# Splitting six units of an input projection in halves of the features, and running the first halves among the units of the modulation

## What was changed

Six of the eight gate units, in the new order u0 u1, v0 v1, v2 v3, are packed in pairs: one load (`"l"`) holds the first eight feature blocks of two units, another (`"h"`) the last eight. The first halves run between modulation units 8 to 15. ScalarE copies their sums in f32 to `PARTIAL`, in the place of blocks of `XT`; VectorE adds the second halves to them (`hi_add`), and the gelu reads the sum from SBUF. u2 and u3 follow as whole units. `W0` is gone, its load is one of the ring. The bias table `biasP` and the copies of `S1` are made behind the gate's normalisation, whose two parts (`gate_sum`, `gate_value`) are interleaved by one step. The cache (`KcT`, `Vc`) is loaded later.

```diff
-    W0 = sb("W0", 47192, [UNITW], BF16)
+    PARTIAL = [sb("part%d" % i, o, [9, 256]) for i, o in enumerate((22736, 25040, 27344, 29648, 32464, 34768))]
...
-    ADA_AFTER = {w_: 13 + w_ for w_ in range(3, 13)}
-    RINGU = [("a", n_) for n_ in range(16)]
-    for w_ in range(1, 13):
-        RINGU += [("i", w_)] + ([("a", ADA_AFTER[w_])] if w_ in ADA_AFTER else [])
+    ADA_AFTER = {w_: 13 + w_ for w_ in range(6, 13)}
+    RINGU = [("a", n_) for n_ in range(8)]
+    for p_ in range(3):
+        RINGU += [("l", p_)] + [("a", n_) for n_ in ((8, 9), (10, 11), (12, 13, 14, 15))[p_]]
+    RINGU += [("h", 0), ("a", 16), ("h", 1), ("a", 17), ("h", 2), ("a", 18)]
+    for w_ in range(6, 13):
+        RINGU += [("i", w_), ("a", ADA_AFTER[w_])]
...
+        def hi_add(G):
+            u, pr = G // 5, PAIRS[G % 5]
+            n, k = (128, 512) if len(pr) == 2 else (64, 256)
+            part = PARTIAL[u][0:n, pr[0]:pr[-1] + 1, :].rearrange("p a b -> p (a b)")
+            e.wait_ge(in_mm, N_LO + G + 1)
+            e.wait_ge(in_ev, G + 1)
+            e.tensor_tensor(part, ps[(N_LO + G) % 5][0:n, 0:k], part, ALU.add).then_inc(in_ha, 1)
...
+        for G in range(10):
+            hi_add(G)
+        ada_evict(16, 7)
+        for G in range(10, 12):
+            hi_add(G)
+        e.wait_ge(ld_vg, 16)
+        gate_sum(0)
+        for it in range(20):
+            for G in (12 + 2 * it, 13 + 2 * it):
+                if G < 30:
+                    hi_add(G)
+            if it < 19:
+                gate_sum(it + 1)
+            gate_value(it)
+            if it in (3, 9, 14, 19):
+                ada_evict(17 + it // 5, 7)
...
+        def lo_evict(u):
+            for G in range(5 * u, 5 * u + 5):
+                part, n = part_of(G)
+                e.wait_ge(in_mm, G + 1)
+                e.activation(part, ps[G % 5][0:n, 0:512 if n == 128 else 256].rearrange("p (a b) -> p a b", b=256),
+                             AF.Identity).then_inc(in_ev, 1)
...
+        for kc in range(8):
+            modulate(kc)
+        for u in range(6):
+            lo_evict(u)
+            for kc in {1: (8, 9), 3: (10, 11), 5: (12, 13, 14, 15)}.get(u, ()):
+                modulate(kc)
...
+        def half_unit(u, hi):
+            kind, k0 = ("h", 8) if hi else ("l", 0)
+            w = unit(RINGU.index((kind, u // 2))).rearrange("p (a k c) -> p a k c", a=2, k=8)
             for p_, pr in enumerate(PAIRS):
+                pt = in_bank((N_LO if hi else 0) + 5 * u + p_)
                 for j, ti in enumerate(pr):
                     o, n = TILES[ti]
+                    for k in range(8):
+                        if u == 0 and p_ == 0 and j == 0:
+                            e.wait_ge(mod_d, k0 + k + 1)
+                            e.wait_ge(mod_a, k0 + k + 1)
+                        i = e.matmul(pt[0:n, j * 256:(j + 1) * 256], HT[:, k0 + k, o:o + n], w[:, u % 2, k, :], start=k == 0, stop=k == 7)
+                i.then_inc(in_mm, 1)
...
-        for i_ in range(3, 8):
-            ada_unit(2 * i_, 6)
-            ada_unit(2 * i_ + 1, 7)
-            if i_ == 3:
-                e.wait_ge(ld_W0, 16)
-            for kc in {3: (0, 1, 2, 3), 4: (4, 5, 6, 7)}.get(i_, (2 * i_ - 2, 2 * i_ - 1)):
-                first_unit(kc)
-        first_unit(14)
-        first_unit(15)
+        ada_unit(6, 6)
+        ada_unit(7, 7)
+        for u in range(6):
+            half_unit(u, False)
+            for n in {1: (8, 9), 3: (10, 11), 4: (12,), 5: (13, 14, 15)}.get(u, ()):
+                ada_unit(n, 6 + n % 2)
...
-        for w in range(1, 8):
+        for u in range(6):
+            half_unit(u, True)
+            for n in {1: (16,), 3: (17,), 5: (18,)}.get(u, ()):
+                ada_unit(n, 7)
+        for w in range(6, 8):
```

More of the change, by code:

```diff
@@ L114, in build_program @@
     GV = sb("GV", 22736, [9, 1024], BF16)
-    T1 = sb("T1", 22736, [16, 256])
+    T1 = sb("T1", 40144, [16, 256])
     biasP = sb("biasP", 27344, [16, 256])
@@ L127, in build_program @@
     SQJ = sb("SQJ", 39496, [1024], BF16)
-    gtmp = [sb("gtmp%d" % i, 36424 + 512 * i, [512]) for i in range(2)]
-    sqt = [sb("sqt%d" % i, 37448 + 512 * i, [512]) for i in range(2)]
+    gtmp = [sb("gtmp%d" % i, 37072 + 512 * i, [512]) for i in range(2)]
+    sqt = [sb("sqt%d" % i, 38096 + 512 * i, [512]) for i in range(2)]
     ssv = [sb("ssv%d" % i, 40008 + 8 * i, [4]) for i in range(2)]
@@ L132, in build_program @@
     mrow = sb("mrow", 40040, [128], BF16)
-    wsT_f = sb("wsT_f", 38472, [8, 128])
+    wsT_f = sb("wsT_f", 27344, [8, 128])
     tri = sb("tri", 39496, [128])
@@ L182, in build_program @@
     sq1 = [sb("sq1_%d" % i, o, [512], BF16) for i, o in enumerate((52432, 52688, 52944, 22288))]
-    FSLOT = [3600, 5648, 7696, 9744, 20496, 50384]
+    FSLOT = [5648, 7696, 9744, 3600, 20496, 50384]
     fring = [sb("fring%d" % i, o, [UNITW], BF16) for i, o in enumerate(FSLOT)]
@@ L188, in build_program @@
     x1L = sb("x1L", 40144, [16, 256])
-    sqf = [sb("sqf%d" % i, 3600 + 256 * i, [512], BF16) for i in range(3)]
-    RB4 = sb("RB4", 4368, [TM])
+    sqf = [sb("sqf%d" % i, 5648 + 256 * i, [512], BF16) for i in range(3)]
+    RB4 = sb("RB4", 6416, [TM])
     ps = [nc.alloc_psum_tensor("ps%d" % i, [128, 512], F32).ap() for i in range(8)]
     ada_order = [u for i in range(8) for u in (i, 8 + i)] + list(range(16, 48))
-    ADA_AFTER = {w_: 13 + w_ for w_ in range(3, 13)}
-    RINGU = [("a", n_) for n_ in range(16)]
-    for w_ in range(1, 13):
-        RINGU += [("i", w_)] + ([("a", ADA_AFTER[w_])] if w_ in ADA_AFTER else [])
+    ADA_AFTER = {w_: 13 + w_ for w_ in range(6, 13)}
[5 more added lines that the diff above has]
+        RINGU += [("i", w_), ("a", ADA_AFTER[w_])]
     RINGU += [("a", n_) for n_ in range(26, 38)] + [("o", 0), ("a", 38), ("o", 1), ("o", 2), ("a", 39)] + [("o", u_) for u_ in range(3, 8)]
@@ L241, in build_program @@
     ld_ring = [sem("ld_ring%d" % i) for i in range(4)]
-    ld_ws, ld_mrep, ld_vg, ld_row, ld_W0 = sem("ld_ws"), sem("ld_mrep"), sem("ld_vg"), sem("ld_row"), sem("ld_W0")
+    ld_ws, ld_vg, ld_row = sem("ld_ws"), sem("ld_vg"), sem("ld_row")
     ld_kvc, ld_vn = sem("ld_kvc"), sem("ld_vn")
@@ L250, in build_program @@
     ws_v, tab_v, tab_mm = sem("ws_v"), sem("tab_v"), sem("tab_mm")
-    in_mm, in_ev = sem("in_mm"), sem("in_ev")
+    in_mm, in_ev, in_ha, gv_g = sem("in_mm"), sem("in_ev"), sem("in_ha"), sem("gv_g")
     gv_sq, gv_rd, gv_ts, gv_pw, gv_o, gvo_v = (sem("gv_sq"), sem("gv_rd"), sem("gv_ts"), sem("gv_pw"),
@@ L289, in build_program @@
     NFM = len(FMG)
-    G_FM = 40
+    N_LO, N_V, G_FM = 30, 20, 70
     NIN = G_FM + NFM
-    UNIT_END = [5 * w + 5 for w in range(8)] + [G_FM + 1 + max(i for i, f in enumerate(FMG) if f[0] // 2 == w) for w in range(5)]
+    UNIT_END = [N_LO + 5 * w + 5 for w in range(8)] + [G_FM + 1 + max(i for i, f in enumerate(FMG) if f[0] // 2 == w) for w in range(5)]
     FM_END = [g - 1 - G_FM for g in UNIT_END[8:]]
@@ L398, in sp @@
         e.dma_start(out=vgain, in_=vgain_d.partition_broadcast(128)).then_inc(ld_vg, 16)
-        e.dma_start(out=wsT_f, in_=wsT_d).then_inc(ld_ws, 16)
         e.dma_start(out=tri, in_=tri_d).then_inc(ld_ws, 16)
-        e.dma_start(out=blkm[0:64, :], in_=blkmask_d).then_inc(ld_mrep, 16)
-        e.dma_start(out=mrep[0:64].rearrange("p a b -> p (a b)"), in_=mrep_d).then_inc(ld_mrep, 16)
+        e.dma_start(out=blkm[0:64, :], in_=blkmask_d).then_inc(ld_ws, 16)
+        e.dma_start(out=mrep[0:64].rearrange("p a b -> p (a b)"), in_=mrep_d).then_inc(ld_ws, 16)
         e.dma_start(out=sinkP, in_=sink_d.partition_broadcast(128)).then_inc(ld_sink, 16)
@@ L405, in sp @@
         e.dma_start(out=blk0, in_=blk0_d).then_inc(ld_sink, 16)
-        e.wait_ge(tab_v, 3)
+        e.wait_ge(gv_sq, 10)
+        e.dma_start(out=wsT_f, in_=wsT_d).then_inc(ld_ws, 16)
+        e.wait_ge(tab_v, 2)
         for j in range(4):
@@ L416, in sp @@
             e.dma_start(out=Vn[0:4, b_, :, :], in_=V[b_ * 4:(b_ + 1) * 4, 8, :, :]).then_inc(ld_vn, 16)
-        e.wait_ge(in_ev, G_FM + 8)
+        e.wait_ge(in_ev, G_FM - N_V + 8)
         for ci in range(2):
@@ L460, in freed @@
                 e.wait_ge(ada_mm, u + 1)
+            elif kind == "l":
+                e.wait_ge(in_mm, 10 * u + 10)
+            elif kind == "h":
+                e.wait_ge(in_mm, N_LO + 10 * u + 10)
             elif kind == "i":
@@ L464, in freed, with load @@
                 e.wait_ge(wo_mm, wo_done(0, u))
-        def ring_load(pos, src):
+        def load(pos):
+            kind, u = RINGU[pos]
+            src = (wada_d[ada_order[u]] if kind == "a" else win_d[u] if kind == "l" else win_d[3 + u] if kind == "h" else
+                   win_d[u] if kind == "i" else wout_d[u])
             if pos >= 4:
@@ L469, in ring_load @@
             e.dma_start(out=ring[pos % 4], in_=src, max_dma_last_dim=4096).then_inc(ld_ring[pos % 4], 16)
[L471 to L477, removed]
         def ffn_load(f):
@@ L499, in pool @@
```

(93 more changed lines are left out.)

## The program it belongs to

```python
def adaln_params(c, w_ada, b_ada):
    mod = jax.nn.silu(c) @ w_ada + b_ada
    return jnp.split(mod[:, None, :], 6, axis=-1)
...
    sh_m, sc_m, gt_m, sh_f, sc_f, gt_f = adaln_params(c, w_ada, b_ada)
    h = rmsnorm(x, g_pre_mix) * (1 + sc_m) + sh_m
    q, k, v, gu, gv = jnp.split(h @ w_in, SPLITS, axis=-1)
...
    gmlp_out, v_rows = gmlp_spatial_gate(jax.nn.gelu(gu), jax.nn.gelu(gv), gmlp_w_s, gmlp_b_s, gmlp_v_gain)
```

## The kernel as it stood

| what | before |
|---|---|
| time, median of 3 runs | 1635.72 us (1631.51 to 1636.25) |
| time of the profiled execution | 1649.66 us |
| its span on the slowest core (all cores 1616.2 to 1647.3) | 1647.3 us |
| busy: TensorE matmul, VectorE, ScalarE, GpSimd | 90%, 37%, 27%, 9% |
| chain that ended last: TensorE, DMA, VectorE, issue, ScalarE | 79%, 12%, 4%, 3%, 2% |
| units 1 to 7 of the projection (L1284), busy | 129.4 us |
| the other five units (L1292), busy | 78.0 us |

### One profiled run, no edit

How to read it: one execution, slowest core, us unless ns; L and a number is a source line. 1 busy time by engine, 2 the same in 40 slices (tenths; PEclk the granted TensorE clock), 3 DMA queues, 4 the chain that set the end, 5 groups by cost and what they waited for, 6 DMA issues and landing times.

```text
span 1647.3 us, 32088 instructions; the slowest of 8 cores (1616.2 to 1647.3 us)
## 1 busy us (share of the span) xinstructions
PE 1485.2 (90%) x12020; PEld 874.6 (53%) x12020; DVE 601.8 (37%) x1492; ACT 446.0 (27%) x971; POOL 151.8 (9%) x189
## 2 busy tenths in 40 slices
PE   2356999998799989799999999999999999999984
PEld 1134888555655776554444444444444444444663
DVE  0043035446865346511012422423423323323457
ACT  2343123346665457611321011010010010010134
POOL 1000023101110000010000000000000000000033
PEclk9986889997599999899999999999999999999997
DMA  9999877889996659596354444453354444545259
GB/s 205 228 165 159 165 128 115 128 132 143 165 157 103 128 136 182 197 164 108 64 102 77 75 84 73 77 103 65 65 103 77 74 83 76 98 82 114 42 71 148
DMA packets 107701, 191.82 MB, mean 116 GB/s; under 512 B 10352, under 2 KB 27616, under 8 KB 107552
## 3 DMA queue, kind: packets, MB, share of 16 engines
q0 software_dynamic: 79936, 152.58, 58.2%
q1 hardware_dynamic: 27616, 37.20, 7.6%
HBM read 317.12 MB, written 18.31 MB: 204 GB/s over the span
## 4 chain that ended last, share of the span: by engine, by line
PE 79%; DMA 12%; DVE 4%; issue 3%; ACT 2%; POOL 0%; DVEq 0%; ACTq 0%; SPq 0%; POOLq 0%
PE ps L1521 29%; PE ps L1509 27%; DMA ring<-wada_u 8%; PE ps L1284 8%; PE ps L1421 5%; PE ps L1292 4%; DMA xc<-xT 2%; DMA fring<-wff_u 2%; PE ps L1196 1%; PE ps L1356 1%; PE ps L1534 0%; DVE S L715 0%; PE ps L1403 0%; DVE PTs L737 0%; PE ps L1381 0%
## 5 line engine op out<-in xcount | busy, mean ns | idle before, releaser
L1521 PE MATMUL ps<-HID,fring 128*128 128x512 bf16 (+3 forms) x3200 | 485.3, 313 | 0.0
L1521 PEld LDWEIGHTS ps<-HID,fring 128*128 128x128 bf16 x3200 | 253.7, 98 | 223.0
L1509 PE MATMUL ps<-MTA,fring 128*128 128x512 bf16 (+2 forms) x1600 | 272.1, 313 | 7.6 <-DMA fring<-wff_u 5.9
L1509 PE MATMUL ps<-GU,fring 128*128 128x512 bf16 (+2 forms) x1600 | 270.2, 312 | 0.0
L1131 ACT ACTIVATE rl<-ps 128x512 f32<-128x512 f32 (+2 forms) x200 | 86.1, 458 | 662.3 <-PE ps L1509 661.3
L873 DVE TENSOR_TENSOR ACC<-ps,ACC 128x512 f32<-128x512 f32 (+2 forms) x352 | 173.4, 516 | 237.9 <-PE ps L1521 237.0
L819 DVE TENSOR_TENSOR HID<-rl 128x512 bf16<-128x512 f32 (+2 forms) x192 | 93.0, 512 | 357.0 <-ACT rl L1131 357.0
L1509 PEld LDWEIGHTS ps<-MTA,fring 128*128 128x128 bf16 x1600 | 126.1, 98 | 123.5 <-issue 11.3
L1509 PEld LDWEIGHTS ps<-GU,fring 128*128 128x128 bf16 x1600 | 126.3, 98 | 116.3 <-issue 3.0
L1284 PE MATMUL ps<-ring,HT 128*128 128x256 bf16 (+1 forms) x1008 | 129.4, 298 | 2.2 <-ACT GU L960 2.2
L1284 PEld LDWEIGHTS ps<-ring,HT 128*128 128x128 bf16 (+1 forms) x1008 | 107.5, 108 | 22.8 <-issue 4.5
(11 more groups left out here) (207 smaller groups left out, 1209.1 us busy)
## 6 DMA issues: line engine op xcount, KB each, us to landing
fring<-wff_u POOLq DMA_DIRECT2D x64, 1024.0 KB, 8.8
ring<-wada_u POOLq DMA_DIRECT2D x40, 1024.0 KB, 16.4
ring<-win_u POOLq DMA_DIRECT2D x12, 1024.0 KB, 9.8
ring<-wout_u POOLq DMA_DIRECT2D x10, 1024.0 KB, 16.7
XT<-xT SPq DMA_DIRECT2D x16, 608.0 KB, 36.4
fring<-wada_u POOLq DMA_DIRECT2D x8, 1024.0 KB, 8.8
xc<-xT SPq DMA_DIRECT2D x16, 256.0 KB, 17.4
xc<-xT SPq DMA_DIRECT2D x32, 128.0 KB, 8.4
```

The lines of the kernel that those rows point to most:

```text
L1509: i = e.matmul(ps[FBANK[(1, G)]][:, 0:n], w[:, kc, j % 2, :], tiles_of(MTA if kc < 8 else MTG, kc % 8, (o, n)), start=kc == 0, stop=kc == 15)
L1521: i = e.matmul(ps[FBANK[(2, G)]][:, 0:n], w[:, k8, (m % 4) * 128:(m % 4 + 1) * 128], HID[:, (g * 8 + k8) % 16, o:o + n], start=k8 == 0, st ...
```

## Expected

Weight loads were taken to bound TensorE until 147 us, and TensorE itself from 158.06 to 290.44 us. Saving 36 us there and losing 21 us in the head gave -15 us, perhaps 3 more: 1618 us, range 1602 to 1638.

## On the chip

The kernel now needs 1.2% more time.

The kernel became slower: 1654.03 us (1653.33 to 1655.03, 4 runs) against 1635.72 us. The ratio over the single runs is 1.0122 with a 95% interval of 1.0111 to 1.0134 (the two medians alone give 1.0112).

What follows compares the result with a forecast made beforehand.

Steps and rivals of the forecast that it cites:

- The additions on VectorE: Adding second halves to the stored first-half sums: 30 additions of about 0.5 us, claimed to cost the kernel no time.
- The projections behind: After the gate units: projections, attention and feed-forward part were claimed unchanged, all starting earlier by what was gained before them.
- Two units, about 36 us: From 158.06 to 290.44 us, where TensorE is the limit: two units of work move to the head, 2 x 18 us saved.
- 21 us were to be lost in the head: Before the second halves: more projection loads precede the last modulation unit, so second halves start near 179 us, not 158 us.
- The ring of four: In the head: last modulation unit can't be requested until the third half load is used up; landing needs at least 8.6 us.
- The sum: Whole kernel: -36 + 21 = -15 us, and perhaps 3 us more if the steadier head keeps the clock up.
- The strongest rival named: First halves at 0.208 us per matmul, 30 us a load; ring stalls, kernel ends near 1647 us; slower by over 0.3%: 0.13.

## Review

### Why the prediction was wrong

The prediction was 1618 us (1602 to 1638), faster; the kernel took 1654.03 us, slower.

**The main cause.** TensorE stood still in the middle of the second halves, on all eight cores, because of one late load. The gate's gain row is requested behind 32 small loads that wait for the end of the modulation. On core 0 it was requested at 186.59 us before the change and first needed at 215.29 us; after the change it was requested at 222.93 us, mostly because the modulation ended 30 us later on that core, and needed from 210.6 us on. VectorE waited 21.7 us for it, the additions of second halves stood behind that wait, and TensorE stood still for 16.3 us (13.5 to 17.3 us on the eight cores), with a lower clock behind. With that one request moved ahead, and nothing else, the kernel took 1630.68 us: 23.3 us less than the change as made, and a ratio of 0.998 to the kernel before.

**The step that failed**, as the prediction put it: "The additions on VectorE, 30 of about 0.5 us, are off the path." Their size was a little more (0.69 us in the trace, 0.42 us for the small ones), but the size didn't decide. They free TensorE's PSUM banks, and VectorE takes its work in order, so whatever stands between two of them is on the path too. The diff shows it: `e.wait_ge(ld_vg, 16)` between the twelfth addition and the thirteenth. The wait was harmless before, when the first `v` unit was the fifth unit; the new order made `v` units the third to sixth. The prediction counted the later end of the modulation for TensorE alone, as 21 us lost, and did not ask which loads start behind that end and what waits for them.

**"The projections behind ... should move forward as a whole."** They did not. From the start of the k, v and q units to the attention the median core took 105.9 us, against 99.5 us before, in part since the gain rows of the gate's second norm were requested behind copies of a bias table (S1) that the change had put later: TensorE's wait for the gate's second mixing went from 1.23 us to 1.7 to 7.1 us. With the gate's first gain early the stretch took 103.2 us. With the copies of S1 early too, that wait fell to 1.0 us on all cores, but the median core still took 102.9 us. The two cores that never waited for a projection unit there took 99.2 and 99.3 us, as before the change, and the six that waited 0.9 to 2.8 us for one took 100.4 to 103.6 us. So the rest goes with that wait; why the unit came late stays open.

**Two units, about 36 us, were to leave the stage in which TensorE is the limit.** The mechanism was right, the size was read from the wrong core. The slowest core of the profile before ran the second stage at a granted clock of 0.81, and its 36 us and its end of 290 us belong to that clock. On a core at 1.00 a unit takes 16.4 us: that core needed 117.1 us for seven units (157.52 to 274.61 us), and the median core with the gain early 86.6 us for what is left (183.1 to 269.7 us), so 31 us are given back.

**21 us were to be lost in the head,** with the last modulation unit at 176 us and the second halves 3 us behind it. Nearly right: on the median core that unit comes at 176.1 us, but it takes some 7 us from there to the second halves. They start at 183.3 us and not at 158.0 us, 25 us later. The ring of four was rightly named as part of it. With the first load of first halves outside the ring, the second halves start 5.1 us earlier and the kernel takes 1623.73 us, against 1629.00 us of the kernel that differs in this alone.

**The sum, as measured** on the median core, without the stop: -31 + 25 = -6 us to the k, v and q units (269.7 against 275.5 us), and 3.7 us lost in the k, v and q units: -2 us. The kernel with the gain early was 3.2 us faster than the one before (1630.68 against 1633.87 us). So even without the stop the change was worth some 3 us and not 18, because what leaves the full stage is nearly paid back in the head. The sum is no finer than that: between the same two profiled executions the stretch from the attention to the feed-forward part, which the change doesn't touch, differs by 3.5 us on the median core.

**The strongest rival named** was that the first halves run at 0.208 us per matmul. They ran at 17.82/137 = 0.13 and 16.22/144 = 0.11 us, so the 1647 us that it forecast lies near the measured time by luck: the loss came from another place. The clock in that stretch was in fact better than before, 0.87 against 0.63.

The Trainium skill, on the page DMA: Bandwidth & Descriptors, section "Issuing engines are not separate DMA queues", says that the time an engine takes to initiate a transfer is usually small relative to the transfer. The trace agrees for the gain's load, 0.55 us to request and 9.24 us to land, and for each of the 16 larger loads ahead of it, 0.89 us and 20.2 us in the median. But the requests of all 32 took 36 us one behind the other, and the gain's load stood behind that sum.

### What to carry to other kernels

When work is moved earlier, list every wait in the in-order stream that it now stands in, and for each one when its load is requested, behind what, and by which queue; here it was a load that nothing had waited for that failed. An addition that gives a matmul its bank back is on the matmul's path, with all that stands ahead of it on its engine. And before a stage is priced, compare its start and end on all cores: the slowest core of one profile can show a clock that the others don't have.

### What the runs showed of the hardware

In the kernel before, two of the eight cores had a lower granted clock through 100 us of unbroken work of TensorE, and not the other two of their die. The windows of 160 to 260 us for cores 1, 2 and 3:

```profile
160.00:260.00 100.00, 100.00 (x1002) 88.74 (x1000) 29.61 (x90) 25.42 (x45) 20.91 (x24) 1.00 0.87 157
```

```profile
160.00:260.00 100.00, 100.00 (x823) 82.19 (x822) 21.02 (x61) 19.73 (x35) 14.69 (x17) 0.80 0.79 136
```

```profile
160.00:260.00 100.00, 100.00 (x833) 82.55 (x831) 21.24 (x63) 19.71 (x35) 15.77 (x19) 0.81 0.79 137
```

1.00 is the level of 2.4 GHz; 0.80 and 0.81 lie between that and the level of 1.2 GHz. On both cores it was 0.81 in each 20 us from 180 to 260 us, while core 0 had 1.00 there. All three are busy for all of the 100 us, so the busy share can't tell them apart; the count of matmuls does, 1002 against 823 and 833. The same 432 matmuls took 49.31 us on core 1 and 57.45 us on core 3, and the k, v and q units started 16.6 us later there. The mean clock over the whole span (0.963 and 0.942) hardly shows it.

The other is what many loads cost the queue that requests them. On SyncE of core 0 after the change, 16 loads of 128 KB took 21.62 us to request, and 16 of at most 4 KB another 14.5 us (208.43 to 222.93 us), while the gain of 512 KB behind them took 0.55 us. It is no fixed price: the same 16 loads of at most 4 KB took 8.4 us on that core before the change (178.23 to 186.59 us). What sets it was not tried.
